# Seven raw weight buffers and three split pairs in place of five and four

### What is the reference?

```python
def swiglu(a, w_gate, w_up, w_down):
    return (jax.nn.silu(a @ w_gate) * (a @ w_up)) @ w_down

for i in range(DEPTH):                       # DEPTH = 2
    a = rms_norm(h, mix_pre_g[i])
    m = mixer_gqa_mla(a, ...) if i % 2 == 0 else mixer_dilated(a, ...)
    h = h + rms_norm(m, mix_post_g[i])
    a = rms_norm(h, ffn_pre_g[i])
    # top 2 of 8 SwiGLU experts (1024 -> 3584 -> 1024) in the odd layer
    f = swiglu(a, ...) if i % 2 == 0 else moe_swiglu(a, ...)
    h = h + rms_norm(f, ffn_post_g[i])
    gate = sigmoid(rms_norm(h, ple_gate_norm_g[i]) @ ple_w_gate[i])
    h = h + rms_norm((p[i] @ ple_w_proj[i]) * gate, ple_post_g[i])
```

### What was edited?

One line sets the sizes of the two rings. `LEAD`, which follows from it, goes from 3 to 2. A split pair takes the space of two raw buffers, so both take the same memory: 5 + 2 x 4 = 7 + 2 x 3 = 13 slots of 8 KB in each partition.

```diff
-SLOT, RAW, SPLIT = 2048, 5, 4
+SLOT, RAW, SPLIT = 2048, 7, 3
 LEAD = SPLIT - 1
```

### What did one profiled run look like?

The page is one execution under the profiler, slowest core; times in us unless marked ns, Lnnn a source line. Parts: engine busy times, 40 slices in busy tenths (PEclk is TensorE's granted clock), DMA queues, the critical chain, the costliest instruction groups (busy, mean ns, idle before and its releaser), DMA issues.

```text
span 1808.2 us, 21461 instructions
## 1 busy us (share of the span) xinstructions
PE 1710.1 (95%) x8903; PEld 1440.7 (80%) x8903; DVE 1237.0 (68%) x1008; ACT 1040.4 (58%) x934; POOL 30.7 (2%) x39
## 2 busy tenths in 40 slices
PE   7698999997999789999999999999999999999996
PEld 6467999986887678878778999997888888887865
DVE  4755544456555488888888645445888888888884
ACT  4454444345444367777777543434777777776763
POOL 1000000000000010000000000000000000002000
PEclk9698999998999899999999999999999999999998
DMA  8703555553552179999999855556999999999960
GB/s 273 291 27 131 187 187 186 187 184 119 187 186 81 46 295 368 354 368 377 344 387 371 306 187 183 183 183 214 357 365 361 386 366 370 377 335 397 373 230 24
DMA packets 190484, 467.16 MB, mean 258 GB/s; under 512 B 7566, under 2 KB 7616, under 8 KB 190368
## 3 DMA queue, kind: packets, MB, share of 16 engines
q1 hardware_dynamic: 183472, 440.62, 68.5%
q0 software_dynamic: 5680, 20.75, 3.1%
q10 hardware_dynamic: 1216, 4.21, 0.6%
HBM read 449.82 MB, written 15.73 MB: 257 GB/s over the span
## 4 chain that ended last, share of the span: by engine, by line
PE 88%; DVE 6%; ACT 3%; DMA 2%; issue 2%; ACTq 0%; SPq 0%; DVEq 0%
PE ps L1299 27%; PE ps L1300 27%; PE ps L1301 27%; PE ps L1285 4%; DVE wlo L384 1%; PE ps L1582 1%; ACT whi L377 1%; PE ps L1357 1%; DMA raw<-in_moe_w_gate 1%; DVE xn L884 1%; DVE h L886 1%; DMA raw<-in_moe_w_down 1%; DVE xTl L852 1%; DVE arena L871 0%; PE ps L1567 0%
## 5 line engine op out<-in xcount | busy, mean ns | idle before, releaser
L384 DVE TENSOR_TENSOR wlo<-raw,whi 128x2048 fp32r<-128x2048 f32 (+1 forms) x422 | 955.4, 2270 | 415.2 <-ACT whi L377 413.9
L377 ACT ACTIVATE whi<-raw 128x2048 fp32r<-128x2048 f32 (+1 forms) x422 | 798.9, 1898 | 424.3 <-PE ps L1301 391.5
L1299 PE MATMUL ps<-wlo,fr_arena 128*128 128x512 f32 (+1 forms) x1428 | 571.8, 400 | 14.2 <-DVE fr_arena L852 11.9
L1300 PE MATMUL ps<-whi,fr_arena 128*128 128x512 f32 (+1 forms) x1428 | 565.8, 396 | 0.0
L1301 PE MATMUL ps<-whi,fr_arena 128*128 128x512 f32 (+1 forms) x1428 | 565.5, 396 | 0.0
L1299 PEld LDWEIGHTS ps<-wlo,fr_arena 128*128 128x128 f32 x1428 | 269.4, 189 | 79.8 <-DVE wlo L384 7.6
L1301 PEld LDWEIGHTS ps<-whi,fr_arena 128*128 128x128 f32 x1428 | 269.7, 189 | 65.1
L1300 PEld LDWEIGHTS ps<-whi,fr_arena 128*128 128x128 f32 x1428 | 269.7, 189 | 61.0
L1299 PE MATMUL ps<-xTl,whi 128*128 128x256 f32 x896 | 254.3, 284 | 2.4 <-DVE xTl L852 2.4
L1300 PE MATMUL ps<-xTh,whi 128*128 128x256 f32 x896 | 254.1, 284 | 0.0
L1301 PE MATMUL ps<-xTh,wlo 128*128 128x256 f32 x896 | 254.1, 284 | 0.0
(11 more groups left out here) (179 smaller groups left out, 877.7 us busy)
## 6 DMA issues: line engine op xcount, KB each, us to landing
raw<-in_moe_w_gate SPq DMA_DIRECT2D x112, 1024.0 KB, 5.7
raw<-in_moe_w_up SPq DMA_DIRECT2D x112, 1024.0 KB, 6.3
raw<-in_moe_w_down SPq DMA_DIRECT2D x112, 1024.0 KB, 5.8
raw<-in_dil_w_qkv SPq DMA_DIRECT2D x18, 1024.0 KB, 5.2
raw<-in_ffn_w_gate SPq DMA_DIRECT2D x14, 1024.0 KB, 5.1
raw<-in_ffn_w_up SPq DMA_DIRECT2D x14, 1024.0 KB, 5.1
raw<-in_ffn_w_down SPq DMA_DIRECT2D x14, 1024.0 KB, 4.9
raw<-in_ple_w_gate SPq DMA_DIRECT2D x8, 1024.0 KB, 4.9
```

The costliest lines, as they stand in the source:

```text
L377: act.activation(whi[:, n % SPLIT, 0:w], raw[:, n % RAW, 0:w], ACT.Copy).then_inc(whi_ok, 1)
L384: dve.tensor_tensor(wlo[:, n % SPLIT, 0:w], raw[:, n % RAW, 0:w], whi[:, n % SPLIT, 0:w].bitcast(F32), ALU.subtract).then_inc(split_ok, 1)
L1299: pe.matmul(out_, lh, rl, start=start, stop=False, skip_group_check=True)
L1300: pe.matmul(out_, lh, rh, start=False, stop=False, skip_group_check=True)
```

### What were the times without the change?

| | before |
|---|---|
| median time | 1803.37 us |
| profiled execution, its own time | 1810.05 us |
| its span in the trace | 1808.2 us |
| mean granted TensorE clock | 0.97 |
| PE busy | 1710.1 us (95%) |
| DVE busy | 1237.0 us (68%) |
| ACT busy | 1040.4 us (58%) |
| `wlo` subtraction (DVE L384), of one | 2270 ns mean, 422 recorded |
| `whi` copy (ACT L377), of one | 1898 ns mean, 422 recorded |
| 1 MB expert chunk, issue to landing | 5.7 to 6.3 us |

### What happened to the run time?

The kernel now needs 0.54% more time.

| | before | after |
|---|---|---|
| median of 20 runs each | 1805.53 us | 1814.15 us |
| lowest to highest | 1795.68 to 1814.94 us | 1803.12 to 1825.67 us |
| ratio to before | | 1.0054, 95% interval 1.0034 to 1.0074 |
| span of the profiled execution | 1808.2 us | 1816.5 us |
| mean granted TensorE clock | 0.97 | 0.969 |

A forecast was written before the change was run, and what follows sets the result against it. The prediction took TensorE to bound the stream of weights. Added waits at changes of expert, 2 x 2.5 + 7 x 0.5 = 8.5 us, less perhaps 1 us at the start and late landings, gave 1811 us, range 1800 to 1828.

The forecast's parts named there:

- TensorE bounds: Whole stream of weights: TensorE sets the pace, having waited only 6.8 us for split weights, 5.3 us of that at the start.
- the steady flow holds with three pairs: Plain experts: a pair is ready in 4.2 us against 5.6 us in hand; slack falls from 4.2 to 1.4 us.
- TensorE's wait grows by up to 2.8 us, at two changes: First and second change of expert, ScalarE stopped after the branch: up to 2.8 us longer, entered as 2 x 2.5 us.
- About 0.5 us at each of seven changes: Before about seven changes VectorE is late; its first subtraction ends about 0.5 us after TensorE needs it: 7 x 0.5 us.
- The gap in front of the full expert is covered: Third change of expert: ScalarE's gap of 9.4 us leads into the full expert, which should just cover it.
- the sum: Over changes of expert: 2 x 2.5 + 7 x 0.5 = 8.5 us, less perhaps 1 us at start and late landings.
- perhaps 1 us for the start and for late landings of weights: Gain from two more raw buffers at the kernel's start and at late landings, taken off the 8.5 us of added waits.
- the way in which the kernel could end faster: Raw ring: its greater length removes late landings that cost more than the waits show; then about 1798 us.

### Why was the prediction right, with three terms mis-sized?

The main cause of the slowdown is the split pair that was given up. TensorE sets the pace, and with three pairs it has two chunks (5.6 us) ready instead of three (8.4 us) whenever the engines that split weights are held up. At two changes of expert ScalarE stands still behind a branch, for 4.70 and 4.20 us before and 4.69 and 4.62 us after, and VectorE waits for its copies. TensorE's waits there grew from 0.91 and 0.39 us to 3.54 and 3.47 us. With three pairs and the five raw buffers of before the kernel measured 1.0072 of before, so the loss does not come from the longer raw ring. With the branches between experts taken out, seven and three measured 0.9958 of before and five and four 0.9965: the difference is gone from the times. It is not gone from the traces: three pairs still cost 4.6 us over six experts, and the longer raw ring gave 3.4 us back.

Point by point:

- TensorE bounds, and the steady flow holds with three pairs: right. A pair is ready 4.2 us after its buffer came free and TensorE has 5.6 us of work in hand. In the profile after, no wait for a split weight lies outside the changes of expert, apart from one of 5.0 us at the start of the kernel, where it was 5.3 us before.
- Behind ScalarE's still stand TensorE's wait grows by up to 2.8 us, at two changes: right, by 2.6 and 3.1 us. The second is above the bound because the still stand itself was 0.4 us longer there than before.
- About 0.5 us at each of seven changes, since VectorE comes late to the next weights: right in kind, mis-sized as a term. The waits were 0.53 to 0.82 us, one in front of each of six experts, but with one wait of 0.54 us an expert is 0.96 us longer (without branches 122.6 against 121.7 us). What the other 0.4 us are stays open.
- The gap in front of the full expert is covered: right. In the kernel after ScalarE stood still for 9.51 us there, and TensorE did not wait for a split weight; the full expert uses a chunk in 5.6 us, so two chunks in hand are 11.2 us.
- What the sum lacked, and so put at nothing: TensorE's clock behind the long waits. Behind waits of 0.9 and 0.4 us the granted clock was 1.00; behind the two of 3.5 us it was 0.83 over 10 us and 0.65 over 8 us, about 1.7 and 2.8 us at full speed (0.17 x 10, 0.35 x 8). With twelve extra matmuls in each wait the clock stayed at 1.00 and the two experts were 2.2 and 3.6 us shorter; of this 0.6 and 1.2 us go to shorter still stands in that execution.
- The mis-sized term on the other side: perhaps 1 us for the start and for late landings of weights. In the profiled pair of runs the last expert and what follows it took 4.9 us less with seven raw buffers, and without branches 3.4 us less. ScalarE's own waits for data misled here. They were 10.3 us in all before, but they came together between 1631 and 1668 us, and ScalarE's lateness made TensorE wait 2.8 us for the hidden rows, a wait filed under another name; behind it the granted clock was 0.87 and 0.95 over 10 us each, about 1.8 us more. The prediction named this as the way in which the kernel could end faster, a longer raw ring that removes landings that cost more than their waits show. It did so, but by less than the lost pair cost.

The clock, left out, added about 4.5 us, and the late landings took away about 4 us more than forecast. These two amounts are of about the same size and opposite, so the forecast rise of 7.6 us (from 1803.4 to 1811 us) came near the measured 9.7 us. The mechanism of the waits was right; the closeness of the number owes something to chance.

The Trainium skill, "Runtime: NRT & Kernel Launch", section "Instruction fetch mechanics", says that instructions are fetched ahead in order only, and that a taken branch to a place outside the pages at hand has to wait for the fetch of the target. The traces agree in part: the stand of 4.7 us lies behind the branch over the full expert's code, three packets of instructions are transferred in the same 6 us of the profile, and without branches the stand is gone. That one of these fetches is what ScalarE waited for is not shown: from 1384 to 1402 us, around a later change without a still stand, four such packets fall as well.

### What carries over to other kernels?

A ring between a preparing engine and the engine that sets the pace is to be sized for the longest hold-up of the preparer, not for the steady flow alone: multiply the stages in hand by the pace, take off the preparation time, and compare what is left (here 1.4 us) with the gaps at branches and phase changes in the trace. In this kernel the buffers ahead of the preparing engine covered late transfers (4.9 us less in the last expert) and did not stand in for the buffer behind it. When a forecast wait of TensorE is several microseconds, add the time at the lower clock behind it, here 1.7 to 2.8 us; and look for it behind the waits that a change removes as well.

### What did the runs show of the hardware?

- A wait of 3.5 us cost TensorE more than itself. Behind it matmuls of 128x512 started every 0.43 us instead of every 0.233 us for 3.4 us (780.42 to 783.83 us of the trace). The Trainium skill, "TensorE: Matmul & The Clock Gate", section "Part 1: The HAM clock gate", tells of the two clock levels, 1.2 and 2.4 GHz, and of idleness as what brings the lower one. The ratio of the two spacings, 1.8, is near the 2 of the levels, and the clock that stayed at 1.00 when the wait was filled agrees as well.
- The same wait does not always bring the lower clock. In all six profiles TensorE waited 2.40 us at the end of the full expert. Behind it the clock fell in two executions (0.83 over 10 us, before and after) and not in the other four; here are the kernel before, and the one with three pairs and five raw buffers:

```profile
1255.00:1265.00 10.00, 8.59 (x30) 6.87 (x31) 5.88 (x4) 6.00 (x7) 0.00 (x0) 0.83 0.84 300
```
```profile
1270.00:1280.00 10.00, 7.59 (x33) 5.87 (x32) 4.83 (x5) 5.93 (x6) 0.00 (x0) 1.00 0.72 231
```

- The next one, expert 4, took 125.43 and 126.25 us behind a fallen clock. Without the fall it took 124.72 us with three pairs, branches or none, and 123.91 us with four pairs and no branches.
- Executions with a lower mean clock were the longer ones. Of the kernel after, the shortest took 1803.12 us at 0.981 and the longest 1825.67 us at 0.968.
- The branches between experts go with a longer time even with four pairs: 0.9965 (0.9942 to 0.9988) without them. Experts 1 and 2 were 1.9 and 1.4 us shorter. TensorE's waits behind the two still stands were 0.91 and 0.39 us of that, and idle times of its own of 0.43 and 0.44 us, which are gone too, are a second part; what makes up the last 0.5 us of each stays open. Expert 4 was 1.5 us shorter as well, but that is the fallen clock of the point above and not the branch.
- The still stands came at the first three changes of expert (4.70, 4.20 and 9.45 us before; 4.69, 4.62 and 9.51 us after), and not at the later ones. Why they spare the later changes stays open.
